# A decoder layer on eight cores: constants and weight preparation moved behind the first x tiles and the input-projection weights

## The chip, the cores and the metric

The kernel runs on the 8 cores of one Trainium2 chip. Each core has one of the 8 prompt sequences and 16 of the 128 sample sequences; every core loads all weights for itself, and the cores do not talk to each other. The time is that of the slowest core on the device, in microseconds. A "us" below is always such a microsecond, and times inside an execution are counted from the first instruction of the core shown.

## What is computed

One layer over a prompt of 2048 tokens and 128 sample tokens per core, width 1024. The core of the reference:

```python
h = _rms_norm(x, norm_g)
proj = jnp.einsum('bld,de->ble', h, w_in)                 # 1024 -> 3584
q, f, i, z_a, u, v, z_b = jnp.split(proj, splits, axis=-1) # seven groups of 512
qf = silu(q); forget = lbr + (1 - lbr) * sigmoid(f); logf = log(forget); k = 1 - forget
o_a, s_new = _hgrn2_chunked(qf, logf, k, i, s0)            # recurrence, 4 heads
o_a = _rms_norm(o_a, hgrn_norm_g) * silu(z_a)
v_n = _layer_norm(gelu(v), sgu_ln_g, sgu_ln_b)
sgu = gelu(u) * _chunk_spatial_mix(v_n, w_s, b_s)          # 128x128 causal mix, 4 heads
out = x + concat(o_a, sgu * silu(z_b)) @ w_out
y = _rms_norm(out, final_norm_g)
```

lbr comes from a softmax over lb_logits, the spatial matrices w_s are masked to their lower triangle.

## The kernel before, in words

Tokens go in macro tiles of 256 (the sample tile has 128). For each, `gen_xn` loads a 128-token tile of x, squares it on ScalarE, forms the reciprocal root on GpSimd, scales x there, transposes it on TensorE and copies it to `hT` on VectorE. `gen_proj` multiplies `hT` with the seven column groups of `w_in_sb`, in the order F, Q, ZA, ZB, U, V, I, through three PSUM banks in turn; ScalarE and VectorE take the results out of the banks. `gen_Hf` and `gen_Hb` do the recurrence, the mix, the output product and the final norm of a tile. In round r the main loop interleaves the projection of macro tile r, the H work of tile r - 1 and `gen_xn` of tile r + 1. The first macro tile is tile 0, the second the sample tile.

The kernel has its own scheduler, `Sched`. Each engine runs its list of instructions in the order in which the Python code adds them. A `Buf` is a name for a buffer: an operation that reads or writes it waits for its last writer, and one that writes also for its readers. A transfer is added to the list of the engine that issues it, and that engine waits, at that place of its list, for what the transfer depends on. All transfers of the kernel before are on SP's list.

The prologue stands in this order. `ld_consts` (the transfers at L414) issues 16 transfers on one semaphore, among them w_s and two copies of ln_b, and writes `Bconst`, both `res`, `xin[0]` and `gv[0]`. `ld_cols` (L436) issues 9 small strided transfers, with ngc (the norm's gains) first; it writes `xin[0]` too, and so waits for the constants. GpSimd's memsets (L446 to L451) write `Bcols` and wait for the columns. Then come the `lncol` steps (L452 to L457, a Tanh on ScalarE among them) and the preparation of the spatial weights: `w_tr` (four fp32 transposes, L468) and masking on VectorE, `w_tile` (L479) and masking, and twice `c_mm`, eight fp32 products each (L491, L492), copied out by ScalarE to `C_P` and `C_S` (L495, L497). The x tiles 0 and 1 follow (`gen_xn`, load at L584, square at L586, transposes at L599, copy to `hT` at L603), and then the main loop.

Weights are loaded in chunks of 128 rows by 512 columns in fp32 (256 KB) and cast to bf16, with ngc as the scale, on ScalarE (L531) and VectorE (L525) in turn. `w_in` has 56 chunks, `w_out` 16. `load_w` stages them in 15 slots that borrow other buffers: slots 0 and 1 are the halves of `xres[0]`, 2 and 3 those of `xres[1]`, 4 to 6 the `s0buf`, then Qt, Kt, Kh, sza, gu, szb and the two `mixT`. A slot's transfer (L519) writes the slot's own name and that of the buffer it borrows, so slots of one buffer wait for each other:

```python
wst_alias = [[Bxres[0]], [Bxres[0]], [Bxres[1]], [Bxres[1]],
             [Bs0buf[0]], [Bs0buf[1]], [Bs0buf[2]], ...]
S.dma("sp", sem_w[k], lambda e, sem, ...: e.dma_start(out=wst[k], in_=src_ap)..., writes=[Bwst[k]] + al)
```

`ensure_w(g)` adds the eight chunks of a group once. In `gen_proj` of the first tile, groups F and Q are added before the first product and one more group after the first half of each group's products; at its end the chunks of `w_out` are added (cast on ScalarE at L529 and VectorE at L523). So transfers, casts and the projection's own work alternate on the lists.

Of the kernel before, what the change touches and what calls it, by code (L numbers as in the profile page):

```python
# [10 lines left out]
AF = mybir.ActivationFunctionType  # L11
ALU = mybir.AluOpType
# [188 lines left out]
def build_nc():  # L201
# [39 lines left out]
    with ExitStack() as es:  # L241
# [140 lines left out]
        Z8 = xin[0][0:8, 512:1024].rearrange("p (h t) -> p h t", h=4)  # L382
# [29 lines left out]
        def ld_consts(e, sem):  # L412
            def d(o, i):
                e.dma_start(out=o, in_=i).then_inc(sem, 16)  # L414
            d(idb[:], c_idb)
            d(idf[:], c_idf)
            d(maskP[:], c_maskP)
            d(maskS[:], c_maskS)
            d(BDf[:], c_BDf)
            d(resetP[:], c_resetP)  # L420
            d(resetS[:], c_resetS)
            d(R8[:], c_R8)
            d(mcol[:], c_mcol)
            d(gf_bc[:], fin_g.partition_broadcast(128))
            d(g_bc[:], ln_g.partition_broadcast(128))
            d(b_bc[:], ln_b.partition_broadcast(128))
            d(bsrow, b_s.rearrange("h t -> (h t)").unsqueeze(0))
            d(res[1][:, 512:640], c_maskPf)
            d(xin[0][:, 0:512], ln_b.partition_broadcast(128))
            d(res[0][:, 0:512].rearrange("p (h s) -> p h s", h=4), w_s.rearrange("h t s -> t h s"))  # L430
        NCONST = 16
        S.dma("sp", sem_c, ld_consts, writes=[Bconst, Bres[0], Bres[1], Bxin[0], Bgv[0]], n=NCONST)

        def ld_cols(e, sem):
            def d(o, i):
                e.dma_start(out=o, in_=i, allow_slow_non_contiguous=True).then_inc(sem, 16)  # L436
            d(ngc[:], norm_g.rearrange("(c p) -> p c", p=128))
            d(lbl[:], lb_logits.rearrange("r (h k) -> k r h", k=128))
            d(ghn[:], hgrn_g.rearrange("(h v) -> v h", v=128))
            d(gln[:], ln_g.rearrange("(h e) -> e h", e=128))  # L440
            for h in range(4):
                d(Z8[:, h, :].rearrange("t (j s) -> t j s", j=16), w_s[h, 0:8, 0:8].unsqueeze(1).broadcast_to([8, 16, 8]))
            d(bsrowS.rearrange("o (h j t) -> o h j t", h=4, j=16), b_s[:, 0:8].unsqueeze(1).broadcast_to([4, 16, 8]).unsqueeze(0))
# [9 lines left out]
        S.op("act", lambda e: e.activation(lncol[:, :, 1], lncol[:, :, 0], AF.Tanh, scale=0.5), reads=[Bcols], writes=[Bcols])
        S.op("dve", lambda e: e.tensor_scalar(lncol[:, :, 3], lncol[:, :, 1], -0.25, 0.25, ALU.mult, ALU.add), reads=[Bcols], writes=[Bcols])
        S.op("dve", lambda e: e.tensor_scalar(lncol[:, :, 2], lncol[:, :, 1], 0.25, -0.25, ALU.mult, ALU.add), reads=[Bcols], writes=[Bcols])
        S.op("dve", lambda e: e.tensor_scalar(lncol[:, :, 0], lncol[:, :, 1], -0.25, 0.25, ALU.mult, ALU.add), reads=[Bcols], writes=[Bcols])
        S.op("dve", lambda e: e.tensor_scalar(lncol[:, :, 1], lncol[:, :, 1], 0.25, 0.75, ALU.mult, ALU.add), reads=[Bcols], writes=[Bcols])  # L457

        Wt = res[0][:, 0:512]
        WcT32 = res[0][:, 512:1024]  # L460
        WbdT32 = res[1][:, 0:512]
        maskPf = res[1][:, 512:640]
        beta_bc = xin[0][:, 0:512]

        def w_tr(e):
            last = None
            for h in range(4):
                last = e.transpose(banks[3][:, 128 * h:128 * h + 128], Wt[:, 128 * h:128 * h + 128], idf[:])  # L468
            return last
        S.op("pe", w_tr, reads=[Bconst, Bres[0]], writes=[BK[3]])  # L470
        for h in range(4):
            S.op("dve", lambda e, h=h: e.tensor_tensor(WcT32[:, 128 * h:128 * h + 128], banks[3][:, 128 * h:128 * h + 128], maskPf, ALU.mult),
                 reads=[BK[3], Bres[1]], writes=[Bres[0]])
        S.op("dve", lambda e: e.tensor_copy(WcTb[:], WcT32), reads=[Bres[0]], writes=[BW])

        def w_tile(e):
            last = None
            for h in range(4):
                last = e.matmul(banks[4][:, 128 * h:128 * h + 128], Z8[:, h, :], R8[:], start=True, stop=True)  # L479
            return last  # L480
        S.op("pe", w_tile, reads=[Bcols, Bconst, Bxin[0]], writes=[BK[4]])
        for h in range(4):
            S.op("dve", lambda e, h=h: e.tensor_tensor(WbdT32[:, 128 * h:128 * h + 128], banks[4][:, 128 * h:128 * h + 128], BDf[:], ALU.mult),
                 reads=[BK[4], Bconst], writes=[Bres[1]])
        S.op("dve", lambda e: e.tensor_copy(WbdTb[:], WbdT32), reads=[Bres[1]], writes=[BW])

        def c_mm(e, Wsrc, brow, bank):
            last = None
            for h in range(4):
                o = bank[:, 128 * h:128 * h + 128]  # L490
                e.matmul(o, beta_bc[:, 128 * h:128 * h + 128], Wsrc[:, 128 * h:128 * h + 128], start=True, stop=False)  # L491
                last = e.matmul(o, ones1[:], brow[:, 128 * h:128 * h + 128], start=False, stop=True)  # L492
            return last
# [21 lines left out]
        def load_w(src_ap, dst_ap, Bdst, scale_ap):  # L515
            k = wcnt[0] % NSLOT
            wcnt[0] += 1
            al = wst_alias[k]
            S.dma("sp", sem_w[k], lambda e, sem, k=k, src_ap=src_ap: e.dma_start(out=wst[k], in_=src_ap).then_inc(sem, 16),  # L519
                  writes=[Bwst[k]] + al)  # L520
            if wcnt[0] % 2 == 0:
                if scale_ap is None:
                    S.op("dve", lambda e, k=k: e.tensor_copy(dst_ap, wst[k]), reads=[Bwst[k]] + al, writes=[Bdst])  # L523
                else:
                    S.op("dve", lambda e, k=k: e.tensor_scalar(dst_ap, wst[k], scale_ap, None, ALU.mult),  # L525
                         reads=[Bwst[k], Bcols] + al, writes=[Bdst])
# [27 lines left out]
        def tiles_of(m):  # L554
            return [2 * m, 2 * m + 1] if m < NMT_P else [NTILE_P]
# [18 lines left out]
        def pow_rsqrt(dst, src, Bdst, Bsrc, scale, width):  # L574
            S.op("dve", lambda e: e.tensor_scalar(dst, src, scale, EPS, ALU.mult, ALU.add), reads=[Bsrc], writes=[Bdst])  # L575
            S.op("pool", lambda e: e.tensor_tensor(dst, dst, mhalf[:, 0:width], ALU.pow), reads=[Bdst, Bcols], writes=[Bdst])  # L576

        def gen_xn(n):
# [5 lines left out]
            S.dma("sp", sem_x[xi], lambda e, sem: e.dma_start(out=xin[xi][:], in_=src).then_inc(sem, 16), writes=[Bxin[xi]])  # L584
# [3 lines left out]
            S.op("pool", lambda e: e.tensor_tensor(rsx[xi][:], rsx[xi][:], mhalf[:, 0:1], ALU.pow), reads=[Brsx[xi], Bcols], writes=[Brsx[xi]])  # L588
# [27 lines left out]
        def gen_proj(m, first=False):  # L616
# [114 lines left out]
            for j, n in enumerate(tiles):  # L731
# [4 lines left out]
                def mmv(e, j=j, bk=bk):  # L736
                    last = None
                    for c in range(8):
# [10 lines left out]
                     reads=[Bvrs[gb], Bcols], writes=[Bvrs[gb]])  # L749
# [257 lines left out]
        for n in tiles_of(MT_ORDER[0]):  # L1007
            run(gen_xn(n))
# [104 lines left out]
```

## Time and profile before

| | |
|---|---|
| runs | 679.52 and 682.1 us, median 680.81 us |
| profiled execution | 681.98 us, span of its slowest core 679.6 us |
| spans of the eight cores | 663.9 to 679.6 us |
| busy share of the span | TensorE 60%, VectorE 44%, ScalarE 40%, GpSimd 30% |
| moved | 57.65 MB per core, 27.3% of the 16 DMA engines' span |

The span runs from the first to the last instruction of a core; the execution's own time lies 2.4 us above it. A busy share is a mean over stages with different limits: in the first 68 us TensorE hardly works, and after 158 us the DMA engines hardly do. PE is TensorE, PEld its weight loads, DVE VectorE, ACT ScalarE, POOL GpSimd; SPq is SP's queue, in which only the issuing of transfers is seen.

### The profile page before, as it was taken

The page shows a single profiled execution, that of the slowest core. Times are in us where ns is not written, and L with a number is a line of the kernel's source. Part 1 is how long each engine was busy: PE and PEld are TensorE (multiplying, and loading weights), DVE is VectorE, ACT ScalarE, POOL GpSimd, SP SyncE. Part 2 cuts the span into 40 slices and gives each one's busy share as a digit, 9 for nine tenths or more (in the row PEclk, how much of TensorE's full clock was granted, in tenths as well). Part 3 has the DMA queues.
Part 4 walks back from the last instruction along what each step waited for, and adds up shares of the span by engine and source line. Part 5 has one row for each costly group of instructions (what it writes and reads, how often), then busy time and mean ns, then how long its engine had stood idle before and what let it go on. Part 6 is the DMA issues. An engine that isn't in the chain of part 4 may idle for free.

```text
span 679.6 us, 9244 instructions; the slowest of 8 cores (663.9 to 679.6 us)
## 1 busy us (share of the span) xinstructions
PE 405.1 (60%) x2832; PEld 264.2 (39%) x2832; DVE 297.7 (44%) x637; ACT 273.0 (40%) x510; POOL 201.6 (30%) x191
## 2 busy tenths in 40 slices
PE   0261535634747733589488669759759839944543
PEld 0140323224425522266256337427526626621211
DVE  0101124524365335554654556456366364455541
ACT  0012273625516442157237427516816723741301
POOL 0102010401332150033632633542542552242333
PEclk9999956785768966679879869869979978986766
DMA  7124566645014324440111021013013101002211
GB/s 116 17 77 133 168 217 213 229 110 185 2 46 123 96 62 132 147 155 32 64 50 51 26 95 63 32 62 95 31 63 93 33 32 63 32 0 75 66 46 62
DMA packets 41637, 57.65 MB, mean 85 GB/s; under 512 B 6893, under 2 KB 24949, under 8 KB 41590
## 3 DMA queue, kind: packets, MB, share of 16 engines
q1 hardware_dynamic: 41590, 57.07, 27.3%
q8 instruction: 23, 0.38, 0.2%
q14 instruction: 24, 0.20, 0.1%
HBM read 43.17 MB, written 13.89 MB: 84 GB/s over the span
## 4 chain that ended last, share of the span: by engine, by line
PE 25%; DVE 19%; issue 14%; ACT 14%; DMA 12%; POOL 9%; SPq 4%; DVEq 1%; POOLq 1%; ACTq 0%
PE bank L974 10%; PE bank L641 6%; DMA xres<-w_in 4%; DVE mixT L963 3%; DVE vrs L751 2%; SPq L519 2%; POOL Qt L717 2%; POOL Kt L722 2%; POOL rso L576 2%; ACT mixT L980 2%; POOL Kh L723 2%; DMA res<-w_s 2%; DVE kk L669 2%; ACT Tt L672 2%; PE bank L739 1%
## 5 line engine op out<-in xcount | busy, mean ns | idle before, releaser
L641 PE MATMUL bank<-hT,w_in_sb 128*128 128x256 bf16 (+1 forms) x1440 | 171.6, 281 | 50.7 <-ACT Tt L665 19.7
L641 PEld LDWEIGHTS bank<-hT,w_in_sb 128*128 128x128 bf16 x1440 | 140.5, 103 | 75.5 <-issue 52.9
L974 PE MATMUL bank<-w_out_sb,mixT 128*128 128x512 bf16 x272 | 89.4, 495 | 46.6 <-DVE t L936 39.2
L974 PEld LDWEIGHTS bank<-w_out_sb,mixT 128*128 128x128 bf16 x272 | 32.2, 121 | 94.9 <-issue 83.3
L980 ACT ACTIVATE mixT<-res 128x1024 bf16<-128x1024 f32 x17 | 17.9, 1055 | 108.7 <-DVE res L977 106.6
L977 DVE TENSOR_TENSOR res<-bank,xres 128x512 f32<-128x512 f32 x34 | 23.5, 692 | 72.5 <-PE bank L974 72.1
L739 PE MATMUL bank<-w_in_sb,hT 128*128 128x512 bf16 x136 | 38.5, 434 | 10.4 <-ACT gu L728 10.4
L984 POOL TENSOR_TENSOR res<-res,gf_bc 128x1024 f32<-128x1024 f32 x17 | 39.9, 2348 | 14.5 <-ACT res L983 14.5
L587 POOL TENSOR_SCALAR rsx<-ssx 128x1 f32<-128x1 f32 x17 | 3.2, 190 | 136.3 <-ACT xn L586 135.8
L754 ACT ACTIVATE vhat<-gv,vrs 128x512 bf16<-128x512 f32 x17 | 13.9, 817 | 71.0 <-DVE vrs L751 55.1
L775 PE MATMUL bank<-w_in_sb,hT 128*128 128x512 bf16 x136 | 39.2, 450 | 1.9 <-DVE w_in_sb L525 1.9
L896 DVE SCALAR_TENSOR_TENSOR s0buf<-s0buf,dcolS,bank 128x128 f32<-128x128 f32 x64 | 22.2, 347 | 37.4 <-PE bank L892 27.7
L717 POOL TENSOR_TENSOR Qt<-qs,E 128x1024 bf16<-128x1024 bf16 (+1 forms) x9 | 18.2, 2026 | 66.2 <-ACT E L707 66.2
L852 DVE SCALAR_TENSOR_TENSOR Sst<-Sst,dcol,bank 128x128 f32<-128x128 f32 x64 | 22.2, 347 | 30.4 <-PE bank L848 25.4
L576 POOL TENSOR_TENSOR rsf<-rsf,mhalf 128x1 f32<-128x1 f32 x17 | 9.2, 542 | 78.9 <-DVE rsf L575 78.9
L576 POOL TENSOR_TENSOR rso<-rso,mhalf 128x4 f32<-128x4 f32 x17 | 17.4, 1022 | 45.9 <-DVE rso L575 45.9
L940 POOL TENSOR_TENSOR mixT<-t,Pm 128x512 bf16<-128x512 bf16 x17 | 19.6, 1150 | 36.8 <-DVE t L936 36.4
L840 PE MATMUL bank<-Spb,Qt 128*128 128x128 bf16 x64 | 12.0, 265 | 28.0 <-DVE Spb L833 27.9
L599 PE MATMUL bank<-idb,xn 128*128 128x128 bf16 x136 | 12.8, 250 | 26.7 <-POOL xn L589 12.5
L748 POOL TENSOR_TENSOR vrs<-vrs,mhalf 128x1 f32<-128x1 f32 x17 | 9.2, 542 | 62.3 <-DVE vrs L747 62.3
L963 DVE SCALAR_TENSOR_TENSOR mixT<-bank,ghn,sza 128x128 bf16<-128x128 bf16 x68 | 23.8, 350 | 5.7 <-DVE mixT L963 0.5
L932 PE MATMUL bank<-WcTb,vhat 128*128 128x128 bf16 x64 | 8.2, 269 | 29.4 <-DVE t L936 26.2
(144 smaller groups left out, 749.5 us busy)
## 6 DMA issues: line engine op xcount, KB each, us to landing
xin<-xp SPq DMA_DIRECT2D x16, 512.0 KB, 4.1
xres<-xp SPq DMA_DIRECT2D x16, 512.0 KB, 3.9
yp<-res SPq DMA_DIRECT2D x16, 512.0 KB, 2.9
xres<-w_in SPq DMA_DIRECT2D x16, 256.0 KB, 3.5
s0buf<-s SPq DMA_DIRECT2D x16, 256.0 KB, 3.0
ss_o<-s0buf SPq DMA_DIRECT2D x16, 256.0 KB, 2.9
s0buf<-w_in SPq DMA_DIRECT2D x12, 256.0 KB, 4.8
mixT<-w_in SPq DMA_DIRECT2D x6, 256.0 KB, 7.0
```

What stands on the lines that cost most here:

```text
L576: S.op("pool", lambda e: e.tensor_tensor(dst, dst, mhalf[:, 0:width], ALU.pow), reads=[Bdst, Bcols], writes=[Bdst])
L641: last = e.matmul(banks[bk][:, bl * NT:(bl + 1) * NT], w_in_sb[:, c, col0:col0 + 128], hTm[:, c, 0:NT], start=(c == 0), stop=(c == 7))
L717: S.op("pool", lambda e: e.tensor_tensor(f2(Qv), f2(qsv), f2(E1v), ALU.mult), reads=Bqs + BE1, writes=[BQt[mb]])
L739: last = e.matmul(banks[bk][:], hTm[:, c, 128 * j:128 * j + 128], w_in_sb[:, c, 512 * G_V:512 * G_V + 512], start=(c == 0), stop=(c == 7))
L775: last = e.matmul(banks[bk][:], hTm[:, c, 128 * j:128 * j + 128], w_in_sb[:, c, 512 * G_I:512 * G_I + 512], start=(c == 0), stop=(c == 7))
L852: S.op("dve", lambda e, h=h: e.scalar_tensor_tensor(Sst[:, hs(h)], Sst[:, hs(h)], dcol[mb][:, h, j:j + 1], banks[5][:, hs(h)], ALU.mult, A ...
L896: S.op("dve", lambda e, h=h, q=q, sbi=sbi, ubank=ubank: e.scalar_tensor_tensor(s0buf[sbi][:, hs(h)], s0buf[sbi][:, hs(h)], dcolS[:, h, q:q ...
L963: S.op("dve", lambda e, h=h: e.scalar_tensor_tensor(mixT[tb][:, h, :], pb5[:, hs(h)], ghn[:, h:h + 1], szav[:, h, sl], ALU.mult, ALU.mult) ...
L974: last = e.matmul(banks[bko][:], mixT[tb][:, c, :], w_out_sb[:, c, 512 * hf:512 * hf + 512], start=(c == 0), stop=(c == 7))
L977: S.op("dve", lambda e, hf=hf, bko=bko: e.tensor_tensor(res[tb][:, 512 * hf:512 * hf + 512], banks[bko][:], xres[tb][:, 512 * hf:512 * hf ...
L980: S.op("act", lambda e: e.activation(mixT[tb][:].rearrange("p c t -> p (c t)"), res[tb][:], AF.Square, accum_out=ssf[tb][:]), reads=[Bres[ ...
L984: S.op("pool", lambda e: e.tensor_tensor(res[tb][:], res[tb][:], gf_bc[:], ALU.mult), reads=[Bres[tb], Bconst], writes=[Bres[tb]])
```

## The change

The prologue is put in another order, and three things are changed to allow it. The memset of mhalf, ones1 and zero_col gets its own name `Bmh` and ngc gets `Bngc`, with a semaphore of its own, in place of `Bcols`. Z8 and the copy of ln_b, which lay in `xin[0]`, move to the buffer `E1`. The two x tiles and the constants are issued by ScalarE instead of SP. The casts wait for `Bngc`, the powers on GpSimd for `Bmh`. All of `w_in` is now added before the lncol steps and the spatial weights; those bodies are unchanged.

```diff
-        Z8 = xin[0][0:8, 512:1024].rearrange("p (h t) -> p h t", h=4)
+        E1f = E1[:].rearrange("p h t -> p (h t)")
+        Z8 = E1f[0:8, 512:1024].rearrange("p (h t) -> p h t", h=4)
...
-        S.dma("sp", sem_c, ld_consts, writes=[Bconst, Bres[0], Bres[1], Bxin[0], Bgv[0]], n=NCONST)
...
-        S.dma("sp", sem_c2, ld_cols, writes=[Bcols, Bgv[1], Bxin[0]], n=9)
...
-                         reads=[Bwst[k], Bcols] + al, writes=[Bdst])
+                         reads=[Bwst[k], Bngc] + al, writes=[Bdst])
...
-        def gen_xn(n):
+        def gen_xn(n, queue="sp"):
...
-        for n in tiles_of(MT_ORDER[0]):
-            run(gen_xn(n))
+        Bmh = Buf("mhalf")
+        Bngc = Buf("ngc")
+        sem_c0 = S.dmasem("const0")
+        S.op("pool", lambda e: e.memset(mhalf[:], -0.5), writes=[Bmh])
...
+        S.dma("sp", sem_c0, lambda e, sem: e.dma_start(out=ngc[:], in_=norm_g.rearrange("(c p) -> p c", p=128),
+                                                       allow_slow_non_contiguous=True).then_inc(sem, 16), writes=[Bngc])
+        g_x0 = [gen_xn(n, queue="act") for n in tiles_of(MT_ORDER[0])]
+        for g in g_x0:
+            next(g)
...
+        S.dma("act", sem_c, ld_consts, writes=[Bconst, Bres[0], Bres[1], Bgv[0]] + BE1, n=NCONST)
...
+        S.dma("act", sem_c2, ld_cols, writes=[Bcols, Bgv[1]] + BE1, n=8)
+
+        ensure_w(W_ORDER[0])
+        ensure_w(W_ORDER[1])
+        for g in g_x0:
+            run(g)
+        for g in W_ORDER[2:]:
+            ensure_w(g)
+        S.op("dve", lambda e: e.tensor_tensor(lncol[:, :, 0], lbl[:, 0, :], lbl[:, 1, :], ALU.subtract), reads=[Bcols], writes=[Bcols])
...
+        S.op("pe", lambda e: c_mm(e, WcT32, bsrow, banks[5]), reads=[Bres[0], Bconst, Bcols, Bgv[0], Bmh] + BE1, writes=[BK[5]])
```

`next(g)` runs the first step of `gen_xn`, the load; `run(g)` the rest. The steps left out between the last two lines are the lncol steps, `w_tr`, `w_tile` and their masking, in the order of before.

## Rows read from the trace of the kernel before

**Rows 1.** Cores: span and mean granted TensorE clock.
```profile
core 1: 679.6 us, clock 0.808
```

**Rows 2.** Stages: stretch, length, busy us (instructions) by engine, PEclk, DMA share, GB/s.
```profile
68.30:139.30 71.00, 38.96 (x225) 24.54 (x226) 24.81 (x42) 34.84 (x52) 9.27 (x8) 0.71 0.59 197
139.30:158.10 18.80, 2.15 (x37) 1.98 (x36) 3.25 (x8) 4.73 (x9) 0.00 (x0) 0.68 0.65 188
```

**Rows 3.** Timeline, constants and columns: start, length, engine, line, operation, count.
```profile
7.96 0.43 SPq L414 DMA_DIRECT2D res<-w_s  x1
19.36 1.09 PE L468 MATMUL bank<-idf,res 128*128 128x128 f32 x4 [19.36 <-DMA res<-w_s]
19.71 0.58 SPq L436 DMA_DIRECT2D lbl<-lb_logits  x1
24.77 0.77 SPq L436 DMA_DIRECT2D gv<-b_s  x1
```

**Rows 4.** SP's waits to 120 us: waited for, us in total, times, longest.
```profile
SPq L111 <- ACT w_in_sb L531: 19.9, 4, 10.8
SPq L111 <- DMA res<-w_s: 10.8, 1, 10.8
```

**Rows 5.** Stretches as in rows 2: the constants' transfers, and large weight transfers.
```profile
4.00:18.00 14.00, 0.00 (x0) 0.00 (x0) 0.00 (x0) 0.00 (x0) 0.00 (x0) 1.00 0.92 142
84.00:94.00 10.00, 3.57 (x16) 2.26 (x16) 4.28 (x9) 6.24 (x10) 1.86 (x3) 0.54 1.02 363
```

**Rows 6.** Timeline, first x tiles, first cast, first load of slot 4.
```profile
49.53 1.06 ACT L586 ACTIVATE xn<-xin 128x1024 bf16<-128x1024 f32 x1 [4.28 <-DMA xin<-xp]
55.41 0.71 ACT L531 ACTIVATE w_in_sb<-xres,ngc 128x512 bf16<-128x512 f32 x1
59.10 0.69 DVE L603 COPY hT<-bank 128x1024 bf16<-128x1024 bf16 x1 [4.05 <-PE bank L599]
60.81 1.38 SPq L519 DMA_DIRECT2D s0buf<-w_in  x3
```

**Rows 7.** Timeline, staging rounds: casts of chunks 10, 14, 17, and slot 4 loads.
```profile
70.35 0.72 ACT L531 ACTIVATE w_in_sb<-sza,ngc 128x512 bf16<-128x512 f32 x1 [1.41 <-DMA sza<-w_in]
74.32 0.72 ACT L531 ACTIVATE w_in_sb<-mixT,ngc 128x512 bf16<-128x512 f32 x1 [1.90 <-DMA mixT<-w_in]
79.64 0.49 DVE L525 TENSOR_SCALAR w_in_sb<-xres,ngc 128x512 bf16<-128x512 f32 x1 [4.27 <-DMA xres<-w_in]
80.74 1.89 SPq L519 DMA_DIRECT2D s0buf<-w_in  x3
104.45 1.28 SPq L519 DMA_DIRECT2D s0buf<-w_in  x3
122.02 1.28 SPq L519 DMA_DIRECT2D s0buf<-w_in  x3
```

**Rows 8.** Timeline, lncol and spatial weights: start, table load, first product, last copy.
```profile
27.77 0.17 DVE L452 TENSOR_TENSOR lncol<-lbl 128x4 f32<-128x4 f32 x1 [27.77 <-POOL zero_col L448]
28.02 1.28 ACT L453 ACT_TABLE_LOAD   x1 [28.02 <-DVE lncol L452]
32.86 0.80 PE L491 MATMUL bank<-res,xin 128*128 128x128 f32 x2
44.65 0.60 ACT L497 ACTIVATE C_S<-bank 128x512 f32<-128x512 f32 x1 [5.19 <-PE bank L492]
```

**Rows 9.** Timeline, first projection: products, Ln, and the first output-weight cast.
```profile
68.28 5.03 PE L641 MATMUL bank<-hT,w_in_sb 128*128 128x256 bf16 x32 [9.28 <-DVE w_in_sb L525]
75.73 3.65 PE L641 MATMUL bank<-hT,w_in_sb 128*128 128x256 bf16 x32 [2.42 <-ACT Tt L665]
92.85 2.08 ACT L672 ACTIVATE Tt<-Tt,lncol 128x256 f32<-128x256 f32 x4
121.78 1.89 PE L739 MATMUL bank<-w_in_sb,hT 128*128 128x512 bf16 x8
139.34 0.61 ACT L529 ACTIVATE w_out_sb<-gu 128x512 bf16<-128x512 f32 x1
```

More of the change, by code:

```diff
@@ L410, in build_nc @@
         STQ = "sp"
[L412 to L430, printed above, removed]
@@ L431, in build_nc @@
-        NCONST = 16
-        S.dma("sp", sem_c, ld_consts, writes=[Bconst, Bres[0], Bres[1], Bxin[0], Bgv[0]], n=NCONST)
[L434 to L443, printed above, removed]
@@ L453, in build_nc @@
[L453 to L456, printed above, removed]
@@ L457, in build_nc @@
[L457 to L493, printed above, removed]
@@ L583, in gen_xn @@
             src, _ = tile_rows(n)
-            S.dma("sp", sem_x[xi], lambda e, sem: e.dma_start(out=xin[xi][:], in_=src).then_inc(sem, 16), writes=[Bxin[xi]])
+            S.dma(queue, sem_x[xi], lambda e, sem: e.dma_start(out=xin[xi][:], in_=src).then_inc(sem, 16), writes=[Bxin[xi]])
             yield
@@ new lines, in build_nc, with ld_consts, d @@
+        for i in range(3):
+            S.op("pool", lambda e, i=i: e.memset(sTm[i][:], 0.0), writes=[BsTm[i]])
+        S.dma("sp", sem_c0, lambda e, sem: e.dma_start(out=ngc[:], in_=norm_g.rearrange("(c p) -> p c", p=128),
[3 more added lines that the diff above has]
+            next(g)
+        def ld_consts(e, sem):
+            def d(o, i):
+                e.dma_start(out=o, in_=i).then_inc(sem, 16)
+            d(idb[:], c_idb)
+            d(idf[:], c_idf)
+            d(maskP[:], c_maskP)
+            d(maskS[:], c_maskS)
+            d(BDf[:], c_BDf)
+            d(resetP[:], c_resetP)
+            d(resetS[:], c_resetS)
+            d(R8[:], c_R8)
+            d(mcol[:], c_mcol)
+            d(gf_bc[:], fin_g.partition_broadcast(128))
+            d(g_bc[:], ln_g.partition_broadcast(128))
+            d(b_bc[:], ln_b.partition_broadcast(128))
+            d(bsrow, b_s.rearrange("h t -> (h t)").unsqueeze(0))
+            d(res[1][:, 512:640], c_maskPf)
+            d(E1f[:, 0:512], ln_b.partition_broadcast(128))
+            d(res[0][:, 0:512].rearrange("p (h s) -> p h s", h=4), w_s.rearrange("h t s -> t h s"))
@@ new lines, in build_nc, with ld_cols, d @@
+        NCONST = 16
+        S.dma("act", sem_c, ld_consts, writes=[Bconst, Bres[0], Bres[1], Bgv[0]] + BE1, n=NCONST)
+        def ld_cols(e, sem):
+            def d(o, i):
+                e.dma_start(out=o, in_=i, allow_slow_non_contiguous=True).then_inc(sem, 16)
+            d(lbl[:], lb_logits.rearrange("r (h k) -> k r h", k=128))
+            d(ghn[:], hgrn_g.rearrange("(h v) -> v h", v=128))
+            d(gln[:], ln_g.rearrange("(h e) -> e h", e=128))
+            for h in range(4):
+                d(Z8[:, h, :].rearrange("t (j s) -> t j s", j=16), w_s[h, 0:8, 0:8].unsqueeze(1).broadcast_to([8, 16, 8]))
+            d(bsrowS.rearrange("o (h j t) -> o h j t", h=4, j=16), b_s[:, 0:8].unsqueeze(1).broadcast_to([4, 16, 8]).unsqueeze(0))
@@ new lines, in build_nc, with w_tr @@
+        maskPf = res[1][:, 512:640]
+        beta_bc = E1f[:, 0:512]
+        def w_tr(e):
+            last = None
+            for h in range(4):
+                last = e.transpose(banks[3][:, 128 * h:128 * h + 128], Wt[:, 128 * h:128 * h + 128], idf[:])
+            return last
+        S.op("pe", w_tr, reads=[Bconst, Bres[0]], writes=[BK[3]])
+        for h in range(4):
+            S.op("dve", lambda e, h=h: e.tensor_tensor(WcT32[:, 128 * h:128 * h + 128], banks[3][:, 128 * h:128 * h + 128], maskPf, ALU.mult),
+                 reads=[BK[3], Bres[1]], writes=[Bres[0]])
@@ new lines, in build_nc, with w_tile @@
+        S.op("dve", lambda e: e.tensor_copy(WcTb[:], WcT32), reads=[Bres[0]], writes=[BW])
+        def w_tile(e):
+            last = None
+            for h in range(4):
+                last = e.matmul(banks[4][:, 128 * h:128 * h + 128], Z8[:, h, :], R8[:], start=True, stop=True)
+            return last
+        S.op("pe", w_tile, reads=[Bcols, Bconst] + BE1, writes=[BK[4]])
+        for h in range(4):
+            S.op("dve", lambda e, h=h: e.tensor_tensor(WbdT32[:, 128 * h:128 * h + 128], banks[4][:, 128 * h:128 * h + 128], BDf[:], ALU.mult),
+                 reads=[BK[4], Bconst], writes=[Bres[1]])
@@ new lines, in build_nc, with c_mm @@
+        S.op("dve", lambda e: e.tensor_copy(WbdTb[:], WbdT32), reads=[Bres[1]], writes=[BW])
+        def c_mm(e, Wsrc, brow, bank):
+            last = None
+            for h in range(4):
+                o = bank[:, 128 * h:128 * h + 128]
+                e.matmul(o, beta_bc[:, 128 * h:128 * h + 128], Wsrc[:, 128 * h:128 * h + 128], start=True, stop=False)
+                last = e.matmul(o, ones1[:], brow[:, 128 * h:128 * h + 128], start=False, stop=True)
+            return last
+        S.op("pe", lambda e: c_mm(e, WcT32, bsrow, banks[5]), reads=[Bres[0], Bconst, Bcols, Bgv[0], Bmh] + BE1, writes=[BK[5]])
@@ L1010, in flagged @@
+        S.op("act", lambda e: e.activation(C_P[:], banks[5][:], AF.Copy), reads=[BK[5]], writes=[BW])
+        S.op("pe", lambda e: c_mm(e, WbdT32, bsrowS, banks[6]), reads=[Bres[1], Bconst, Bcols, Bgv[1], Bmh] + BE1, writes=[BK[6]])
+        S.op("act", lambda e: e.activation(C_S[:], banks[6][:], AF.Copy), reads=[BK[6]], writes=[BW])
         def flagged(g, flag):
```

30 lines of the change are left out of this document (15 added, 15 removed).

## The prediction

> **What bounds the kernel now.** I read the spans first: core 1 is the slowest, and its span of 679.6 us is the execution's 682.0 us less 2.4 us around it [rows 1]. Next came the table of stages. From 139.3 us on the work is the regular rounds plus one stall on the output weights (139.3 to 158.1 us, where TensorE is busy 2.15 us of 18.8) [rows 2]. The code after that point is the same before and after, so only the prologue can move the time. I mark its end by the first cast of an output weight on ScalarE, at 139.34 us [rows 9]. Everything behind it is queued behind that cast and those after it, so each microsecond by which it moves should move the end by a microsecond. The question is when that cast comes after the change.
>
> The prologue has three parts now. First the constants: their sixteen transfers are issued by 8.4 us, and the last, w_s, lands at 19.36 us, where TensorE's first transpose was waiting for it [rows 3]. SP stood 10.8 us in the wait for it before the column loads [rows 4]. Second, the preparation of the spatial weights, from the first lncol step at 27.77 us to C_S at 44.65 us [rows 8]; only then are the x tiles and weights issued. Third, the first projection, which runs *while* its weights arrive: its first matmul is at 68.28 us, with the first 8 of 56 weight chunks cast [rows 9], and it goes on as the others come in. In 68.3 to 139.3 us TensorE is busy 39 of 71 us and the DMA engines 0.59 of the time [rows 2]: loading is the bound there, but the projection is hidden in it.
>
> **The loading itself.** A round is 15 staging slots (3.93 MB). Slots 0 and 1 share one buffer name, and so do 2 and 3, so the transfer into slot 1 waits for the cast out of slot 0, and 3 for 2. That is what SP waits for: 19.9 us on ScalarE casts up to 120 us [rows 4]. I count rounds by the transfer into slot 4 (first s0buf): 60.81, 80.74, 104.45 and 122.02 us [rows 6, 7]. So the rounds take 19.9, 23.7 and 17.6 us. The middle one has casts queued on ScalarE behind activations of the projection, which the change removes from there; I take 19.9 for the first round and the mean of the two undisturbed ones, 18.8, for the other two.
>
> **What the change does to each engine's order.** SP issues ngc and goes straight to the weights. ScalarE issues the two x tiles and the 16 constants, then must wait until *all* constants have landed, because the column loads write E1, which the constants also write. Behind that wait on ScalarE stand the eight column loads, every even-numbered cast (chunks 0, 2, 4, ...) and the squares of x. SP waits for those casts: slot 1 cannot be loaded before chunk 0 is cast. So one weight chunk is loaded early, and the other 55 are held by the constants after all. All 56 casts now stand on ScalarE and VectorE ahead of the lncol steps, and the preparation and the whole first projection follow. Nothing of the projection overlaps the loading any more.
>
> **The sum, new time of each mark.**
> 1. Constants landed: 19.3 us, plus the extra traffic (two x tiles and slot 0, 1.31 MB). At 363 GB/s, the rate of a stretch of large transfers, that is 3.6 us; at 142 GB/s, the rate of the constants' own stretch, 9.2 [rows 5]; at nothing if it fits between. x is of the large kind: 22.9 us, bounds 19.3 and 28.5.
> 2. Column loads: eight issues took from 19.71 to 25.54 us on SP, 5.8 us [rows 3]. No ScalarE-issued transfer is in the trace, so I price it the same. Chunk 0 is cast at 28.7. One activation table load, 1.28 us [rows 8], may come first; it goes into the upper bound.
> 3. From the cast of chunk 0 to the load of slot 4 is 60.81 - 55.41 = 5.4 us [rows 6]: T0 = 34.1 us, 26.7 earlier than before.
> 4. First round: 19.9 us, plus the x tiles, whose chain now sits between casts 16 and 17. It takes 59.10 + 0.69 - 49.53 = 10.3 us [rows 6] and starts when chunk 14 is cast, T0 + 14.2 (75.04 - 60.81). VectorE, in order, reaches chunk 17 only behind the second hT copy, at T0 + 24.5 instead of T0 + 18.8 [rows 7]: 5.7 us lost. T1 = 59.7, T2 = 78.5, T3 = 97.3.
> 5. The last seven chunks end at slot 10 (sza), cast 10.3 us after the round's mark (71.07 - 60.81) [rows 6, 7]: weights complete at 107.6 us.
> 6. Preparation, before hidden under nothing and now too: 44.65 - 27.77 = 16.9 us, of which 11.8 are the fp32 products from 32.86 on [rows 8]. The first two TensorE steps of it can run early, which may give back up to 1 us. Projection starts at 124.5.
> 7. Projection with every weight resident. 160 matmuls of 256 columns at 3.65/32 = 0.114 us make 18.3 us; 32 of 512 columns at 1.89/8 = 0.236 make 7.6; one x transpose 1.0: 26.9 us. A first group started after idling took 5.03 instead of 3.65, so 1.4 more. The third bank waits for the Silu of q, which on ScalarE stands behind Tanh, two table loads and 2.08 us of Ln [rows 8, 9]; following the three banks I get 2.5 us of such gaps and 2.1 us of tail behind the last matmul. Sum 33 us; below 29 if the gaps hide, above 42 if TensorE runs at the 0.71 mean of the stage now [rows 2]. End mark: 157.5 us.
>
> Against 139.3 that is +18.2 us. The profiled execution's 682.0 would become 700.2; it lies 1.2 above the median of the runs (680.8), so I forecast 699 us. What is gained, 26.7 us of earlier loading and rounds without projection work between casts, is less than what is lost, 16.9 us of preparation and 33 us of projection put behind the loading, which used to run inside or ahead of it.
>
> Costed at nothing: the memsets without their wait and the narrower buffers for mhalf and ngc (GpSimd and VectorE are idle then); E1 in place of xin for scratch (E1 is next written inside the projection, behind the products that read it); 18 issues on ScalarE, which has nothing else until its casts. If that cover went, 18 issues at about 0.43 us, 7.7 us, would count. The sample tile's load stays where it is on SP and finds its buffer free.
>
> Two rules bear on terms 1 to 3. The Trainium skill, "DMA: Bandwidth & Descriptors", Rules for kernel authors, says that spreading transfers over SP, ACT and GpSimd brings no bandwidth, since all run on the same 16 engines. By that, term 1 stands; with engines of its own for each queue it would be 19.3, and the sum 695. No run here shows a ScalarE-issued transfer yet. The Trainium skill, "TensorE: Matmul & The Clock Gate", Architectural detail, says that ScalarE's and VectorE's queues are strict FIFO. It speaks against putting a wait for slow transfers ahead of casts: were casts able to pass it, slot 0 would be cast by some 6 us, T0 would be near 11, and the sum would end some 23 us earlier, near 676. The 10.8 us that SP stood in the same wait agree [rows 4].
>
> **The rivals.**
> - *Smaller loss (26%).* The extra transfers fit between the constants (19.3), all rounds take 17.6 us and the projection 29: T0 = 30.5, T3 = 89, weights at 99.2, end mark 145.1, +5.8 us, 687 us. For it: the last undisturbed round did take 17.6. Against it: the constants' stretch has its DMA engines 0.92 busy [rows 5], so little fits.
> - *Larger loss (14%).* The extra traffic at 142 GB/s, the table load, rounds of 19.9 us, the projection at 42: weights at 116.7, end mark 176, +37 us, up to 717 us; half of these mishaps give 708.
> - *Faster (3%).* The overlap lost is paid back if loading becomes purely DMA-bound, without the waits of slot 1 on slot 0. It breaks even from weights complete at 139.3 - 49.9 = 89.4, a mean round of (89.4 - 34.1 - 5.7 - 10.3)/3 = 13.1 us. At 363 GB/s a round is 3.93 MB/363 = 10.8 us and the end mark about 133, 674 us; faster by 2% needs 667. Against it: the slots still share names, and the shortest round is 17.6.
> - *The change doesn't do what it says (inside the forecast).* Weights are issued first but stay behind the constants. Only slot 0 is really early; should slots 1 to 14 load before 20 us too, T0 is some 20 us earlier and the time about 679.
>
> **Numbers.** Forecast 57%, with its own range 693 to 706; the others as given. A measurement of this kernel can tell about 2%, 13.6 us, from no change. Forecast and larger loss lie nearly all beyond 694.4, the smaller loss within 2%: slower 0.70, same 0.27, faster 0.03. The range takes in the smaller loss from its middle and the larger up to its middle: 687 to 711.
>
> **What would show it.** Right: ScalarE idle from about 9 us until its column loads near 23 us; only one w_in transfer before the first cast near 29; slot-4 marks near 34, 60, 78 and 97; no matmul with w_in before about 120; the first output-weight cast near 157; the rest of the trace shifted unchanged. Wrong: many w_in transfers before 25 us, rounds under 15 us, or a projection shorter than 27 us.

## The result and the profile after

| | before | after |
|---|---|---|
| median of the runs | 680.5 us (10 runs) | 702.7 us (11 runs) |
| profiled execution | 682.0 us | 699.5 us |
| span of its slowest core | 679.6 us | 698.0 us |
| chunk 0 of w_in cast | 55.4 us | 26.3 us |
| last chunk of w_in cast | 132.2 us | 103.9 us |
| first output-weight cast (end mark) | 139.3 us | 156.4 us |

The changed kernel is slower: the ratio is 1.031, 95% interval 1.028 to 1.034. Weights are complete 28.3 us earlier, and the prologue still ends 17.1 us later. The medians differ by 22 us and the two profiled executions by 17.5, because the profiled one of before lies 1.4 above its median and that of after 3.2 below.

These are rows of the timeline of the prologue after, in the order of time (columns as in [rows 3]; ACTq is ScalarE's queue):

```profile
14.17 0.60 ACTq L937 DMA_DIRECT2D res<-w_s  x1
20.93 0.38 ACTq L959 DMA_DIRECT2D lbl<-lb_logits  x1
21.34 0.61 ACTq L959 DMA_DIRECT2D ghn<-hgrn_g  x1
24.11 0.75 ACTq L959 DMA_DIRECT2D gv<-b_s  x1
25.00 1.28 ACT L445 ACT_TABLE_LOAD   x1 [25.00 <-issue]
26.30 0.72 ACT L445 ACTIVATE w_in_sb<-xres,ngc 128x512 bf16<-128x512 f32 x1
31.64 1.38 SPq L433 DMA_DIRECT2D s0buf<-w_in  x3
55.94 1.28 SPq L433 DMA_DIRECT2D s0buf<-w_in  x3
75.03 1.28 SPq L433 DMA_DIRECT2D s0buf<-w_in  x3
93.52 2.17 SPq L433 DMA_DIRECT2D s0buf<-w_in  x3
103.90 0.49 DVE L439 TENSOR_SCALAR w_in_sb<-sza,ngc 128x512 bf16<-128x512 f32 x1 [1.65 <-DMA sza<-w_in]
104.31 0.16 DVE L974 TENSOR_TENSOR lncol<-lbl 128x4 f32<-128x4 f32 x1
119.68 10.78 PE L555 MATMUL bank<-hT,w_in_sb 128*128 128x256 bf16 x80
151.06 0.55 POOL L662 TENSOR_TENSOR vrs<-vrs,mhalf 128x1 f32<-128x1 f32 x1
156.39 0.61 ACT L443 ACTIVATE w_out_sb<-gu 128x512 bf16<-128x512 f32 x1
```

ScalarE issues all constants by 14.8 us, then does nothing until 20.9, when they have landed. The four s0buf rows are the round marks that answer [rows 6, 7]. Line L974, the first preparation step, starts as the last cast ends, at 104.3 us; before, it ran at 27.77 us [rows 8]. The first matmul with w_in comes at 119.7 us, against 68.28 [rows 9].

The same stages as [rows 2], cut at the last cast, the end of the preparation, the mark, and the end of the output-weight stall:

```profile
26.30:104.30 78.00, 2.88 (x20) 2.27 (x20) 14.81 (x30) 22.27 (x32) 3.72 (x6) 1.00 0.61 194
104.30:119.70 15.40, 13.57 (x41) 9.79 (x42) 4.04 (x16) 0.81 (x2) 0.00 (x0) 1.00 0.20 77
119.70:156.40 36.70, 30.71 (x229) 22.20 (x228) 8.96 (x18) 19.43 (x30) 9.06 (x8) 0.95 0.00 1
156.40:174.50 18.10, 1.95 (x32) 1.80 (x32) 3.22 (x8) 4.68 (x9) 0.00 (x0) 0.63 0.60 183
```

The first of these rows shows what is lost: in 78 us of loading TensorE is busy 2.9 us. In the third row TensorE works 31 of 37 us and the DMA engines 0.00. Before, both were busy in one stage (39 of 71 us and 0.59, [rows 2]). The stall on output weights is 18.1 us, nearly as before (18.8).

Behind that the kernel is unchanged: a round of the steady part takes 54.6 us in both, as the first Tanh of two neighbouring rounds shows, first of before, then of after:

```profile
516.71 1.06 ACT L665 ACTIVATE Tt<-bank 128x512 f32<-128x512 f32 x2
571.32 1.07 ACT L665 ACTIVATE Tt<-bank 128x512 f32<-128x512 f32 x2
```
```profile
535.05 1.06 ACT L579 ACTIVATE Tt<-bank 128x512 f32<-128x512 f32 x2
589.66 1.06 ACT L579 ACTIVATE Tt<-bank 128x512 f32<-128x512 f32 x2
```

The distance between the kernels is 18.3 us there and 17.1 at the mark.

### The profile page after: what moved, and what is told of

Its sections match the earlier page's. It is cut to its first block, busy times and chain, and to the rows that moved or that the text cites. A ratio compares the mean times of both kernels' runs of the same rounds, so it can differ in the third digit from the quotient of the medians.

```text
span 698.0 us, 9234 instructions; the slowest of 8 cores (687.0 to 698.0 us)
## 1 busy us (share of the span) xinstructions
PE 401.3 (57%) x2832; PEld 262.8 (38%) x2832; DVE 294.0 (42%) x637; ACT 273.4 (39%) x510; POOL 201.1 (29%) x191
## 4 chain that ended last, share of the span: by engine, by line
PE 24%; DVE 19%; issue 15%; ACT 14%; DMA 10%; POOL 10%; SPq 3%; ACTq 3%; DVEq 1%; POOLq 1%
PE bank L888 9%; PE bank L555 7%; DMA xres<-w_in 3%; DVE mixT L877 3%; SPq L433 3%; POOL Kt L636 2%; POOL Kh L637 2%; POOL Qt L631 2%; DVE vrs L665 2%; POOL rso L490 2%; ACT Tt L586 2%; ACT mixT L894 2%; ACTq L937 2%; DVE bb L594 2%; DVE kk L583 2%
## 5 line engine op out<-in xcount | busy, mean ns | idle before, releaser
L555 PE MATMUL bank<-hT,w_in_sb 128*128 128x256 bf16 (+1 forms) x1440 | 166.8, 277 | 20.7 <-ACT Tt L579 16.7
L555 PEld LDWEIGHTS bank<-hT,w_in_sb 128*128 128x128 bf16 x1440 | 139.1, 102 | 42.6 <-issue 22.1
L894 ACT ACTIVATE mixT<-res 128x1024 bf16<-128x1024 f32 x17 | 17.9, 1054 | 109.1 <-DVE res L891 106.8
L513 PE MATMUL bank<-idb,xn 128*128 128x128 bf16 x136 | 11.6, 234 | 64.7 <-POOL xn L503 55.1
L689 PE MATMUL bank<-w_in_sb,hT 128*128 128x512 bf16 x136 | 42.3, 477 | 0.0
L653 PE MATMUL bank<-w_in_sb,hT 128*128 128x512 bf16 x136 | 36.9, 420 | 8.0 <-ACT gu L642 8.0
L513 PEld LDWEIGHTS bank<-idb,xn 128*128 128x128 bf16 x136 | 9.3, 105 | 68.2 <-issue 67.9
L631 POOL TENSOR_TENSOR Qt<-qs,E 128x1024 bf16<-128x1024 bf16 (+1 forms) x9 | 18.2, 2026 | 50.1 <-ACT E L621 50.1
L1001 PE MATMUL bank<-R,E 8*128 8x128 f32 x8 | 2.0, 432 | 51.1 <-DVE lncol L979 51.1
L583 DVE TENSOR_SCALAR kk<-Tt,lncol 128x256 bf16<-128x256 f32 (+1 forms) x36 | 22.1, 665 | 15.3 <-ACT Tt L579 15.0
```

The source lines that it names most:

```text
L555: last = e.matmul(banks[bk][:, bl * NT:(bl + 1) * NT], w_in_sb[:, c, col0:col0 + 128], hTm[:, c, 0:NT], start=(c == 0), stop=(c == 7))
L583: S.op("dve", lambda e, h=h: e.tensor_scalar(kkv[:, h, :], Tv[:, h, :], lncol[:, h, 2:3], lncol[:, h, 3:4], ALU.mult, ALU.add), reads=fT(h ...
L631: S.op("pool", lambda e: e.tensor_tensor(f2(Qv), f2(qsv), f2(E1v), ALU.mult), reads=Bqs + BE1, writes=[BQt[mb]])
L653: last = e.matmul(banks[bk][:], hTm[:, c, 128 * j:128 * j + 128], w_in_sb[:, c, 512 * G_V:512 * G_V + 512], start=(c == 0), stop=(c == 7))
L689: last = e.matmul(banks[bk][:], hTm[:, c, 128 * j:128 * j + 128], w_in_sb[:, c, 512 * G_I:512 * G_I + 512], start=(c == 0), stop=(c == 7))
L894: S.op("act", lambda e: e.activation(mixT[tb][:].rearrange("p c t -> p (c t)"), res[tb][:], AF.Square, accum_out=ssf[tb][:]), reads=[Bres[ ...
```

## The experiments

The theory was that the time went because preparation and projection now stand behind the loading, where one stood ahead of it and the other ran beside it. The rivals were that ScalarE's wait for the constants holds the weights, and that the staging slots' waits are what counts. Ten more kernels test these. Times are ratios to the kernel before, run in the same session (medians of before 678 to 680 us).

### Overlap given back: only F and Q ahead of the projection

```diff
-        for g in W_ORDER[2:]:
-            ensure_w(g)
```

> The changed kernel, but only groups F and Q are loaded and cast ahead of the spatial weights and the projection; the other five groups are added inside the first projection, as in the kernel before. Theory (the 21 us were lost because the preparation, 15.4 us, and the first projection, 36.7 us, now stand behind the whole loading instead of beside it): first matmul with w_in near 70 us instead of 119.7, first output-weight cast near 132 us instead of 156.4, time near 674 us, below both kernels. Rival (the time is lost because ScalarE's wait for the constants holds the weights): that wait is still there, first cast still at 26 us, so the time stays near 700 us.

Measured: 674.3 us, ratio 0.991 (0.988 to 0.994). Marks in the profile:

```profile
27.38 0.72 ACT L445 ACTIVATE w_in_sb<-xres,ngc 128x512 bf16<-128x512 f32 x1
71.36 10.95 PE L555 MATMUL bank<-hT,w_in_sb 128*128 128x256 bf16 x80
127.99 0.61 ACT L443 ACTIVATE w_out_sb<-gu 128x512 bf16<-128x512 f32 x1
```

The mark is 4 us earlier than I expected, the time as expected. Two lines less turn +3.1% into -0.9%, with everything else of the change in place and ScalarE's first cast no earlier (27.4 us against 26.3). That speaks for the overlap and against the wait as the cause.

### The loss alone: all of w_in ahead of the projection, in the kernel before

```diff
         for n in tiles_of(MT_ORDER[0]):
             run(gen_xn(n))
+        for g in W_ORDER:
+            ensure_w(g)
```

> The kernel before with one part of the change alone: all 56 chunks of w_in are loaded and cast behind the x tiles and ahead of the projection; constants, preparation and queues as before. Theory (overlap lost): slot-4 marks near 61, 81, 100, 118 us, last w_in cast near 129, then a projection of 36.7 us, first output-weight cast near 166 us, time near 706 us. Rival (constants on ScalarE's list and their wait are the cause): neither is here, so the time stays near 681 us.

Measured: 696.6 us, ratio 1.026 (1.023 to 1.028), with no transfer on ScalarE at all. The end mark is 157.0 us, as late as in the changed kernel, but I had expected 166 and 706 us. These rows show why:

```profile
68.66 5.21 PE L641 MATMUL bank<-hT,w_in_sb 128*128 128x256 bf16 x32 [9.34 <-DVE w_in_sb L525]
126.67 0.48 DVE L525 TENSOR_SCALAR w_in_sb<-sza,ngc 128x512 bf16<-128x512 f32 x1 [0.83 <-DMA sza<-w_in]
156.98 0.61 ACT L529 ACTIVATE w_out_sb<-gu 128x512 bf16<-128x512 f32 x1
```

From the end of the last cast to the mark it is 29.8 us, not 36.7. TensorE's list has no preparation in front of the projection here, so it fills the first three banks (48 products) from 68.66 us on, while the loading goes on. Only what must leave the banks waits for the casts.

### Where the preparation stands

The two lines move behind the spatial weights:

```diff
-        for g in W_ORDER[2:]:
-            ensure_w(g)
...
         S.op("act", lambda e: e.activation(C_S[:], banks[6][:], AF.Copy), reads=[BK[6]], writes=[BW])
+        for g in W_ORDER[2:]:
+            ensure_w(g)
```

> The changed kernel with one step moved: lncol and the spatial weights stand behind the x tiles and ahead of the last 40 chunks, all of which still stand ahead of the projection. Theory (the preparation's 15.4 us are on the path behind the loading, and here run beside it; its two copies on ScalarE hold the casts of one round): last w_in cast some 7 us later than 104, projection right behind it, first output-weight cast near 148 us instead of 156.4, time near 694 us. Rival (preparation costs nothing where it stands): 702 us or more.

Measured: 684.6 us, ratio 1.011 (1.007 to 1.015), 9 us better than I expected. In the profile:

```profile
70.67 6.67 PE L555 MATMUL bank<-hT,w_in_sb 128*128 128x256 bf16 x48
110.21 0.49 DVE L439 TENSOR_SCALAR w_in_sb<-sza,ngc 128x512 bf16<-128x512 f32 x1 [1.38 <-DMA sza<-w_in]
110.58 5.42 PE L555 MATMUL bank<-hT,w_in_sb 128*128 128x256 bf16 x32 [33.24 <-ACT Tt L579]
140.43 0.61 ACT L443 ACTIVATE w_out_sb<-gu 128x512 bf16<-128x512 f32 x1
```

Three banks (48 products) are filled at 70.67 us; then TensorE waits 33 us for Tanh, which stands behind the casts on ScalarE. The last cast is at 110.7 us (my 7 us of delay were right: 6.3), and the mark follows 29.7 us later, against 52.0 in the changed kernel. So the preparation's place cost 22.3 us behind the last cast: its own 15.4 us, and 6.9 us by which the projection is shorter here (29.7 against 36.7), where the 48 products are done beforehand. The kernel above, with the preparation in its old place, gives 29.8 for the same. I had priced the first and missed the second.

### Is it ScalarE's wait for the constants?

```diff
-        S.dma("act", sem_c, ld_consts, writes=[Bconst, Bres[0], Bres[1], Bgv[0]] + BE1, n=NCONST)
+        S.dma("act", sem_c, ld_consts, writes=[Bconst, Bres[0], Bres[1], Bgv[0]] + BE1[0:4], n=NCONST)
...
-        S.dma("act", sem_c2, ld_cols, writes=[Bcols, Bgv[1]] + BE1, n=8)
+        S.dma("act", sem_c2, ld_cols, writes=[Bcols, Bgv[1]] + BE1[4:8], n=8)
```

> The changed kernel, with the two uses of E1 named apart, so that the column loads no longer wait for the constants on ScalarE. Theory: the wait (14.8 to 20.9 us) goes, the first cast moves from 26.3 to near 20 us, every later mark of the prologue by the same 6 us, time near 696 us. Rival (the constants' hold is what made the change slower): at least 18 us back, near 682 us. Rival (loading is bound elsewhere, the hold is hidden): no change, 702 us.

Measured: 698.2 us, ratio 1.028 (1.025 to 1.030), which overlaps the changed kernel's interval. The wait is gone, and the first cast still comes at 25.8 us:

```profile
14.49 0.94 ACTq L959 DMA_DIRECT2D lbl<-lb_logits  x1
15.46 3.82 ACTq L959 DMA_DIRECT2D ghn<-hgrn_g  x1
19.31 2.11 ACTq L959 DMA_DIRECT2D gln<-ln_g  x1
25.77 0.72 ACT L445 ACTIVATE w_in_sb<-xres,ngc 128x512 bf16<-128x512 f32 x1
```

Issuing ghn took ScalarE 3.82 us where it takes 0.61 when the constants have landed. In place of waiting ahead of the issue, the engine is held in it, until about the same time. My theory of this term (6 us back) fell. The hold itself is still there, as issue time, so this run cannot tell whether it is the cause of the loss; that it isn't, the first two runs show: with the hold in place the loss was gone, and without it 2.6% were lost.

### The staging slots' waits

```diff
-        wst_alias = [[Bxres[0]], [Bxres[0]], [Bxres[1]], [Bxres[1]],
+        Bxh = [Buf("xh%d" % i) for i in range(4)]
+        wst_alias = [[Bxh[0]], [Bxh[1]], [Bxh[2]], [Bxh[3]],
...
-                  writes=[Bxres[tb]])
+                  writes=[Bxres[tb], Bxh[2 * tb], Bxh[2 * tb + 1]])
```

> The changed kernel, with the two halves of each xres named apart as staging slots, so slot 1 no longer waits for the cast out of slot 0 nor 3 for 2. Theory (rounds of 19 to 24 us are set by that wait, not by the DMA engines): all 15 slots are loaded beside the constants, the casts then run at the DMA engines' 363 GB/s, last w_in cast near 65 us instead of 104, first output-weight cast near 117 us, and the later stall on output weights falls from 18 to some 10 us: time near 655 us. Rival (rounds are bound by the DMA engines or by the casts): rounds shrink by under 3 us each and the time stays above 690 us.

Measured: 666.9 us, ratio 0.982 (0.979 to 0.984). Round marks:

```profile
3.76 2.29 SPq L434 DMA_DIRECT2D s0buf<-w_in  x3
44.23 1.28 SPq L434 DMA_DIRECT2D s0buf<-w_in  x3
58.57 1.32 SPq L434 DMA_DIRECT2D s0buf<-w_in  x3
67.46 1.60 SPq L434 DMA_DIRECT2D s0buf<-w_in  x3
82.08 0.49 DVE L440 TENSOR_SCALAR w_in_sb<-sza,ngc 128x512 bf16<-128x512 f32 x1 [1.30 <-DMA sza<-w_in]
133.64 0.61 ACT L444 ACTIVATE w_out_sb<-gu 128x512 bf16<-128x512 f32 x1
137.80 0.84 ACT L580 ACTIVATE Tt<-bank 128x256 f32<-128x256 f32 x2
```

Rounds of 14.3 and 8.9 us stand where there were 19.1 and 18.5, so the false wait of slot 1 on slot 0 and of 3 on 2 set them. I was 12 us too low: with 15 weight transfers beside them the constants land at 36.15 instead of 20.93 us, ScalarE waits for them until then, and the last cast came 18 us later than I thought. From the end of the last cast to the mark (133.6 us) it is still 51.1 us. The mark is 22.8 us earlier than in the changed kernel, and the stall behind it, up to the first Tanh of the next round, is 4.2 us in place of 18.1: output weights are staged in the same slots, so this edit gains a second time behind the mark, where I had expected 10 us.

The same edit in the kernel before, whose order I take as given:

> The kernel before with one edit that is not part of the change: the halves of each xres named apart as staging slots. Theory (a round of loading is set by slots waiting for each other's casts, in either order of the prologue): the x tiles are issued at 44.6 us as before, the 15 slots load at once behind them, first matmul with w_in near 63 us, the projection takes some 43 us with the casts in it, first output-weight cast near 107 us instead of 139, output stall 4 us instead of 18, time near 640 us. Rival (loading in this order is bound by casts queued behind the projection's activations): the mark stays above 125 us and the time above 662.

Measured: 636.9 us, ratio 0.939 (0.936 to 0.941); end mark 109.8 us and a stall of 4.3, close to what I expected. And in the changed kernel with the overlap given back, with and without ScalarE's wait:

> The changed kernel with only F and Q ahead of the projection and the xres halves named apart. The constants' wait on ScalarE is still there, and with 15 slots loading beside them the constants land near 36 us, so the first cast is near 41 us. Theory: x tiles done near 56, preparation to 72, first output-weight cast near 115 us, time near 648 us: later than the kernel before with the halves alone, so the reordering itself buys nothing while ScalarE waits. Rival (reordering is worth its 20 us and more once loading overlaps again): below 630 us.

> As the changed kernel with F and Q alone ahead and the xres halves apart, and the column loads no longer waiting for the constants. Theory: first cast near 18 us instead of 41, the preparation still needs the constants (near 36 us) and is done near 55 us, first output-weight cast near 100 us, time near 635 us. Rival (the constants and x, not the wait, are late because the weights share their DMA engines): first cast early but x or constants later, no more than 3 us better than with the wait.

Measured: 642.5 us (0.948, 0.943 to 0.954) and 643.8 us (0.947, 0.943 to 0.951); I had expected 648 and 635. With the slots apart and the overlap back, the reordered prologue is still about 1% behind the old order. Its casts start at 40.3 us, against 54.6 there, but the preparation follows them, and the first matmul with w_in comes at 70.8 us against 60.8. Taking the wait away changes nothing that can be told. In the second of these kernels ScalarE is held in one issue for 12.80 us; the last row is the stretch meanwhile, with the DMA engines 0.81 busy:

```profile
15.31 4.80 ACTq L960 DMA_DIRECT2D lbl<-lb_logits  x1
20.14 12.80 ACTq L960 DMA_DIRECT2D ghn<-hgrn_g  x1
40.68 1.33 ACT L446 ACTIVATE w_in_sb<-xres,ngc 128x512 bf16<-128x512 f32 x2
```
```profile
20.00:33.00 13.00, 0.00 (x0) 0.00 (x0) 1.46 (x3) 0.00 (x0) 0.00 (x0) 1.00 0.81 166
```

### The projection's missing 3.7 us

GpSimd's Kt and Kh go into a function that the first projection calls behind group V instead of ahead of U:

```diff
+            def kt_kh():
...
+            if not first:
+                kt_kh()
...
+            if first:
+                kt_kh()
             for j, n in enumerate(tiles):
```

> The changed kernel with GpSimd's Kt and Kh of the first projection moved behind the v group's powers. Theory (the first projection took 36.7 us and not 33 because the power of the first v tile stood 2 us behind Kt and Kh on GpSimd): power of the first v tile at 149 us instead of 151, first output-weight cast near 154 us instead of 156.4, time 2 us less. Rival (the tail is set by something else): mark within 0.5 us of 156.4.

Measured: 697.4 us, ratio 1.029 (1.025 to 1.032), not to be told from the changed kernel, and the slowest core's mark at 156.5. The step I named did move (149.30 us instead of 151.06), and its gain was lost in the next:

```profile
149.30 0.55 POOL L665 TENSOR_TENSOR vrs<-vrs,mhalf 128x1 f32<-128x1 f32 x1 [2.09 <-DVE vrs L664]
149.96 0.16 DVE L668 SCALAR_TENSOR_TENSOR vrs<-mv,vrs 128x1 f32<-128x1 f32 x1 [0.80 <-POOL vrs L665]
153.52 2.13 POOL L637 TENSOR_TENSOR Kt<-kk,bb 128x1024 bf16<-128x1024 bf16 x1
153.66 2.01 DVE L668 SCALAR_TENSOR_TENSOR vrs<-mv,vrs 128x1 f32<-128x1 f32 x1 [0.80 <-POOL vrs L665]
156.48 0.61 ACT L443 ACTIVATE w_out_sb<-gu 128x512 bf16<-128x512 f32 x1
```

The VectorE step that took 0.16 us for the first v tile took 2.01 for the second, and ended as GpSimd's Kt did (155.65 us).

### A version from all of this

From the changed kernel: the xres halves apart; only F ahead of the x tiles; identity, ngc and F first on SP, x on ScalarE, then constants and columns on SP, so that no cast stands behind their issue; the spatial weights inside the first projection.

`hooks[0]` is w_tr, w_tile, masking and c_mm, `hooks[1]` the copies to C_P and C_S:

```diff
             yield from fm_group(G_Q, ev_q)
+            if first:
+                hooks[0]()
...
             yield from fm_group(G_ZB, ev_zb)
+            if first:
+                hooks[1]()
...
+        ensure_w(W_ORDER[0])
+        for g in g_x0:
+            run(g)
...
-        S.dma("act", sem_c2, ld_cols, writes=[Bcols, Bgv[1]] + BE1, n=8)
+        S.dma("sp", sem_c2, ld_cols, writes=[Bcols, Bgv[1]] + BE1[4:8], n=8)
```

> A version from what the runs so far showed. From the changed kernel: only group F stands ahead of the x tiles; the bf16 identity, ngc and F are issued first by SP, the x tiles by ScalarE, and the constants and columns by SP behind F, so that ScalarE's casts are not held; the xres halves are apart; the spatial weights stand inside the first projection, behind Q, and their copies on ScalarE behind ZB. Theory (what costs is work standing alone, and ScalarE held while it issues): first cast near 10 us, x tiles done near 25, first matmul with w_in near 27 us, lncol near 30, first output-weight cast near 90 us against 110 in the kernel before with the halves alone, time near 617 us. Rival (loading 18 MB is the floor of the prologue, and the kernel before with the halves is there already): mark above 105 us, time above 632.

Measured: 626.4 us, ratio 0.924 (0.921 to 0.927), the best of all.

```profile
10.82 1.33 ACT L446 ACTIVATE w_in_sb<-xres,ngc 128x512 bf16<-128x512 f32 x2
25.81 6.06 PE L558 MATMUL bank<-hT,w_in_sb 128*128 128x256 bf16 x32 [1.05 <-DVE hT L518]
39.24 0.16 DVE L981 TENSOR_TENSOR lncol<-lbl 128x4 f32<-128x4 f32 x1
56.09 0.77 PE L1021 MATMUL bank<-res,E 128*128 128x128 f32 x2 [8.92 <-DVE res L1002]
71.32 0.60 ACT L609 ACTIVATE sza<-bank 128x512 bf16<-128x512 f32 x1 [14.37 <-PE bank L558]
96.32 0.61 ACT L444 ACTIVATE w_out_sb<-gu 128x512 bf16<-128x512 f32 x1
```

Which of its changes carries how much the runs don't separate. The early marks came as expected. The lncol steps, which on VectorE stand behind Q's casts, came 9 us later than I thought, and ScalarE waited 14.4 us for ZA, whose products stand behind the fp32 ones on TensorE. I take these for the reason why the mark is 96.3 and not 90; no run tests it. The time is 626 instead of 617 us.

## Why the prediction was right

I forecast 699 us, slower, by +18.2 us at the end mark; measured were 702.7 us and +17.1 us at the mark of the slowest core. By its steps:

| step | forecast | measured |
|---|---|---|
| 1. constants landed | 22.9 | 20.9 us |
| 2. chunk 0 cast | 28.7 | 26.3 us, table load included |
| 3. T0 | 34.1 | 31.6 us |
| 4. rounds | 25.6, 18.8, 18.8 | 24.3, 19.1, 18.5 us |
| 5. weights complete | 107.6 | 104.4 us |
| 6. preparation | 16.9 | 15.4 us |
| 7. projection | 33 | 36.7 us |
| end mark | 157.5 | 156.4 us |

*Constants and columns (1, 2).* The constants landed 1.6 us later, between nothing and the 3.6 of large transfers; extra traffic and later issue (w_s at 14.2 instead of 8.0 us) are not told apart in this. The columns' issue, the same eight on both sides, took 3.9 us instead of 5.8: the four small w_s transfers 1.55 instead of 2.80, ghn 0.61 instead of 1.00. The 18 issues on ScalarE ahead of them, costed at nothing and at 7.7 us without cover, took 13.7 us, up to 14.8; that stayed hidden, because the constants landed only at 20.9. The table load, which I kept for the upper bound, is there. What I said of the *wait* was incomplete: where it was removed, issuing itself held ScalarE. The forecast did not hang on it.

*Rounds (3 to 5).* Right in size and in cause: the first round, with the x chain in it, is 5.2 us longer than the second (5.7 forecast), and naming the halves apart showed that the slots' waits set the others.

*Preparation (6).* I allowed up to 1 us back for two TensorE steps that could run early; only w_tr did, and it had done so before (19.36 us in [rows 3]). Read as in the forecast, from the first lncol step to C_S (104.31 to 119.90 us), it took 15.6, and the 1.3 us less are Tanh's table load (1.28 us in [rows 8]), which it did not need there.

*Projection (7).* The one term that was too small. TensorE worked on it until 152.2 us, 32.5 us after its start against 30.9 in my sum; 1.0 of that is waiting (3.5 us against 2.5). The granted clock was 0.95 there, so the upper bound from 0.71 did not come in. The tail behind it was 4.2 us, not 2.1. In the trace the power of the first v tile stands 2.2 us behind Kt and Kh on GpSimd, an engine that my by-hand run through the banks left out. That this wait is what made the tail long is not shown: the run that moved Kt and Kh lost its gain one step later.

*What I missed and what hid it.* I took the old and new projection as alike apart from overlap. The runs with the preparation elsewhere show that its place in TensorE's list also keeps the first 48 products from running during the loading, 6.9 us. The sum held that correctly only because it started the projection behind the preparation, where the code puts it.

*What cancelled.* Steps 1 to 6 came out 4.8 us too long (the projection starts at 119.7 us, not 124.5) and step 7 3.7 us too short. So the mark is 1.1 us off partly by luck, though no term is off by more than 4 us.

*The two rules.* The constants on ScalarE's queue landed 15 us later (36.15 instead of 20.93) when, with the halves apart, 15 weight slots were loading on SP's. The Trainium skill, "DMA: Bandwidth & Descriptors", Rules for kernel authors, which has all queues on the same 16 engines, agrees. Chunk 0's data was there 10.1 us after its issue, by some 12 us; ScalarE cast it at 26.3, behind the columns and the table load. The Trainium skill, "TensorE: Matmul & The Clock Gate", Architectural detail, which has ScalarE's queue in strict order, agrees too.

What stays open: the medians differ by 4.7 us more than the profiled pair. The eight cores' marks differ by 17.3 us on average and their spans by 20.0, so part of the gap arises behind the mark, and most of that at the very end: at the first square of x behind the stall it is 17.1 us on average, two rounds on 17.9, still 17.8 some 70 us ahead of the end, and 20.0 at the end. Over the last 50 us of a core the mean granted clock is 0.60 on each of the eight after, and 0.64 to 0.71 before. Whether that makes these last 2 us, and why the same code is granted less there, the runs don't show. Also open is what stops an issue on ScalarE; that it stops while the DMA engines are busy with earlier transfers is all that was seen.

## What to carry to other kernels

Putting all loads first gains only if the work that ran beside the loading can still run beside it: with lists in program order, count what now stands *behind* the last cast before counting how much earlier the first load starts. Check whether the loading is bound by transfers or by two staging buffers that share a name; here that false wait was worth 6% in the kernel before, twice what the reordering lost. Keep slow transfers off the list of an engine that must cast or activate: here one issue held ScalarE for 12.8 us after the wait had been taken out.

## What the runs showed of the hardware

- An issue can hold its engine: the same 2 KB column transfer (ghn) took 0.61 us to issue on ScalarE with the earlier transfers landed, 3.82 us right behind 16 constants and two x tiles, and 12.80 us when 15 weight transfers had been issued on the other queue besides. A wait taken out of the program came back as issue time.
- A 0.16 us VectorE step on one column took 2.01 us while GpSimd ran a 128x1024 bf16 product, and ended with it (155.7 us).
- The fp32 products of the preparation took 11.6 us in both kernels, 108.1 to 119.7 us after, though TensorE had stood idle some 51 us before this preparation and 10 before the old one; the granted clock was 1.00 in both stretches.
